# Folding the affine rows of three layer norms into the next block's modulation columns

### What is the reference?

```python
def layer_norm(x, g, b):
    mu = jnp.mean(x32, axis=-1, keepdims=True)
    var = jnp.mean(jnp.square(x32 - mu), axis=-1, keepdims=True)
    return (x32 - mu) * lax.rsqrt(var + LN_EPS) * g + b

def modulate(x, shift, scale):
    return x * (1.0 + scale) + shift

# layer 0: f = attention (windowed + latent), then f = moe
# layer 1: f = bidirectional S5 scan, then f = moe
x = layer_norm(alpha * x + gate * f(modulate(x, shift, scale)), g, b)   # four times
```

### What does the change do?

Three norms (behind mixer 0, MoE 0 and mixer 1; the last norm stays as it was) write only (t - mean) * rstd to X, in one VectorE pass for each request. Six small loads at the kernel's start bring g and b of these norms as columns. At the start of the next block VectorE folds them into the modulation columns: the scale column times g, and the shift column plus the old scale times b. The block loads g and b as rows too, and once the transposes have read a request's X, GpSimd brings X to the full norm by two passes of 128x1024, in place; the next norm waits for that. The rows lie in memory that is free at that time: the S5 taps' tile in MoE 0, a half of the S5 tile MF in mixer 1, and a tile of the expert ring in MoE 1, where SyncE then waits for GpSimd's fourth pass before it issues the loads of step 2. The folded norms no longer load g and b at their own end. Some semaphores are merged.

```diff
@@ -218,6 +218,8 @@
         G = sb("G", [P, 2, REQ, D])
         COL = sb("COL", [P, 4, REQ, KD])
         eps = sb("eps", [P, 2])
+        ln_columns = sb("ln_columns", [P, 3, 2, KD])
+        bias_scaled = sb("ln_bias_scaled", [P, REQ, KD])
         raw_tiles = sb("raw", [P, RING, SLOT])
         raw = [raw_tiles[:, i, :] for i in range(RING)]
         gate_rows = nc.dram_tensor("gate_rows", [DEPTH, NE, REQ * TOK], F32, kind="Internal").ap()
@@ -249,6 +256,39 @@
             links["dve"] += 1
             ins.then_inc(dve_link, 1)
             dve.wait_ge(dve_link, links["dve"])
+
+        def load_ln_columns(sp):
+            for n, (name, l) in enumerate(LN_BEFORE):
+                for i, part in enumerate(("_g", "_b")):
+                    sp.dma_start(ln_columns[:, n, i, :], t[name + part][l].rearrange("(p k) -> p k", k=KD)).then_inc(ln_columns_landed, 16)
+
+        def fold_affine(dve, n, s, columns_ready):
+
+            dve.wait_ge(ln_columns_landed, 96)
+            dve.wait_ge(*columns_ready)
+            gain, bias = [ln_columns[:, n, i, :].unsqueeze(1).to_broadcast([P, REQ, KD]) for i in range(2)]
+            dve_step(dve, dve.tensor_tensor(bias_scaled[:, :, :], COL[:, s + 1, :, :], bias, ALU.mult))
+            dve.tensor_tensor(COL[:, s + 1, :, :], COL[:, s + 1, :, :], gain, ALU.mult).then_inc(affine_folded, 1)
+            dve.tensor_tensor(COL[:, s, :, :], COL[:, s, :, :], bias_scaled[:, :, :], ALU.add).then_inc(affine_folded, 1)
+
+        def pool_step(pool, ins):
+
+            links["pool"] += 1
+            ins.then_inc(pool_link, 1)
+            pool.wait_ge(pool_link, links["pool"])
+
+        def load_gain_bias(sp, n, gb):
+            name, l = LN_BEFORE[n]
+            for i, part in enumerate(("_g", "_b")):
+                sp.dma_start(gb[:, i, :], t[name + part][l:l + 1, :].partition_broadcast(P)).then_inc(gain_bias_landed, 16)
+
+        def scale_back(pool, n, gb, turned):
+
+            pool.wait_ge(gain_bias_landed, 32 * n + 32)
+            for r in range(REQ):
+                pool.wait_ge(turned, 2 * r + 2)
+                pool_step(pool, pool.tensor_tensor(X[:, r, :], X[:, r, :], gb[:, 0, :], ALU.mult))
+                pool.tensor_tensor(X[:, r, :], X[:, r, :], gb[:, 1, :], ALU.add).then_inc(scaled_back, 1)
 
@@ -384,6 +428,8 @@
                     dve_step(dve, i)
 
                 def summed(r):
+                    if self.before is not None:
+                        dve.wait_ge(scaled_back, 2 * self.before + r + 1)
                     dve_step(dve, dve.scalar_tensor_tensor(self.tmp[:, r, :], X[:, r, :], ALPHA, self.tmp[:, r, :], ALU.mult, ALU.add,
                                                            accum_out=self.st[:, r, 0:1]))
                     dve.tensor_scalar(self.st[:, r, 1:2], self.st[:, r, 0:1], 1.0 / D, None, ALU.mult).then_inc(self.mean, 1)
@@ -396,27 +442,31 @@
                     dve_step(dve, dve.scalar_tensor_tensor(X[:, r, :], self.tmp[:, r, :], self.st[:, r, 1:2], self.gb[:, 0, :],
                                                            ALU.subtract, ALU.mult))
                     rstd(r)
-                    dve.scalar_tensor_tensor(X[:, r, :], X[:, r, :], self.rs[:, r, 1:2], self.gb[:, 1, :], ALU.mult, ALU.add).then_inc(self.done[r], 1)
-                dve.wait_ge(gate_landed[self.l][self.ffn], 32)
+                    dve.scalar_tensor_tensor(X[:, r, :], X[:, r, :], self.rs[:, r, 1:2], self.gb[:, 1, :], ALU.mult, ALU.add).then_inc(self.done, 1)
+                dve.wait_ge(gate_landed, 32 * (2 * self.l + self.ffn + 1))
                 gated(0)
                 summed(0)
                 gated(1)
                 summed(1)
-                dve.wait_ge(self.landed, 32)
                 dve.wait_ge(self.mean, 4)
-                scaled(0)
-                scaled(1)
-                for r in range(REQ):
-                    dve.wait_ge(self.done[r], 1)
+                if self.folded:
+                    for r in range(REQ):
+                        rstd(r)
+                        dve.tensor_scalar(X[:, r, :], self.tmp[:, r, :], self.st[:, r, 1:2], self.rs[:, r, 1:2],
+                                          ALU.subtract, ALU.mult).then_inc(self.done, 1)
+                else:
+                    dve.wait_ge(self.landed, 32)
+                    scaled(0)
+                    scaled(1)
+                dve.wait_ge(self.done, REQ)
 
             def scalar(self, act, between=None):
                 act.wait_ge(s_eps, 1)
                 act_step(act, act.activation(self.rs[:, 0, 3:4], eps[:, 0:1], ACT.Sqrt))
                 for r in range(REQ):
                     act.wait_ge(self.mean, 2 * r + 2)
-                    act.activation(PS[:, self.banks[2 * r]:self.banks[2 * r] + 2, :].rearrange("p b n -> p (b n)"), self.tmp[:, r, :], ACT.Square,
-                                   bias=self.st[:, r, 2:3], accum_out=self.mv[:, r, 0:1]).then_inc(self.var, 1)
-                    act.wait_ge(self.var, r + 1)
+                    act_step(act, act.activation(PS[:, self.banks[2 * r]:self.banks[2 * r] + 2, :].rearrange("p b n -> p (b n)"), self.tmp[:, r, :],
+                                                 ACT.Square, bias=self.st[:, r, 2:3], accum_out=self.mv[:, r, 0:1]))
                     act.activation(self.rs[:, r, 0:1], self.mv[:, r, 0:1], ACT.Sqrt, bias=eps[:, 0:1], scale=1.0 / D).then_inc(self.std, 1)
                     if r == 0 and between:
                         between(act)
@@ -915,6 +965,7 @@
                         mix0_slice(sp, 3)
                         for r, x in enumerate(("x_prompt", "x_sample")):
                             sp.dma_start(X[:, r, :], t[x][0]).then_inc(s_x, 16)
+                        load_ln_columns(sp)
                         for k in range(RING, KD):
                             sp.wait_ge(w_used, k - RING + 1)
                             mix0_slice(sp, k)
@@ -1382,7 +1433,7 @@
                     w_out.dve_between = lambda dve, b: parts.vector(dve) if b == 0 else None
                     w_out.pe_before = lambda pe, b: pe.wait_ge(part_ready, 4) if b == 2 else None
                     norm = Norm("ln_mix0", 0, 0, [4, 5, 6, 7], lambda e, r: e.wait_ge(w_out.mm, 8), scope, t["ln_mix_g"][0:1, :], t["ln_mix_b"][0:1, :],
-                                tmp=in0.merged)
+                                tmp=in0.merged, folded=True)
                     with nc.Block() as block:
                         @block.sync
                         def _(sp):
@@ -1549,6 +1600,8 @@
                 dve.memset(self.TM[:, 0:1], 0.0).then_inc(self.k_out, 1)
 
             def taps_out(self, dve, m):
+                if m == 0:
+                    dve.wait_ge(scaled_back, 2)
                 dve.wait_ge(self.k_mm, m + 1)
                 dve.tensor_copy(self.taps[:, :, m, :], PS[:, 3, 3 * P:4 * P].rearrange("p (s c) -> p s c", s=CH)[:, ::-1, :]).then_inc(self.k_out, 1)
 
@@ -1822,7 +1876,8 @@
                         HT = columns(spare[:, :])
                         xg = [sb(f"{n}gathered{i}", [P, KD, 2 * P], F32, scope) for i in range(2)]
                     shared = ring[shared_at]
-                    mod = Channels(n + "mod", 2, HT, (ffn1_columns if l else ffn0_columns, 64))
+                    mod = Channels(n + "mod", 2, HT, (affine_folded, 4 * l + 2))
+                    gb_before = (ring[9][:, D:3 * D] if l else taps[:, :, :, :].rearrange("p s a c -> p (s a c)")).rearrange("p (i d) -> p i d", i=2)
                     xh = sb(n + "x_high", [P, REQ, KD, P], F32R, scope)
                     xl = sb(n + "x_low", [P, REQ, KD, P], F32R, scope)
                     xf = xg[1][:, :, :].rearrange("p k t -> p (k t)").rearrange("p (r k t) -> p r k t", r=REQ, k=KD)
...
+                                tmp=rows_of(rest[0]), gb=rows_of(rest[1]), gate=gate_rows_of, small=route[:, R_TRI:R_TRI + 36],
+                                before=2 * l, folded=not l)
                     ups = lambda i, q: tile(i, q)[:, 0:2 * D].rearrange("p (a k f) -> p k a f", a=2, k=KD)
                     whole = lambda i: sets[i % before][:, :, :].rearrange("p q x -> p (q x)")
                     ups_from = lambda i, at: whole(i)[:, bass.ds(at, 2 * D)].rearrange("p (a k f) -> p k a f", a=2, k=KD)
...
+                            load_gain_bias(sp, 2 * l, gb_before)
                             self.load_down(sp, shared, t["sh_w_down"][l], s["shared_down_landed"])
                             if side:
                                 side.first(sp)
@@ -1895,6 +1952,8 @@
                             for i in range(1, steps):
                                 if l and i == 1:
                                     continue
+                                if l and i == 2:
+                                    sp.wait_ge(scaled_back, 6)
                                 g = self.base(i) - self.further(i)
                                 wait(sp, s["up"], i - before + 1)
                                 for q in range(self.further(i), 4):
...
```

(54 more changed lines are left out.)

### Where does the old version spend its time?

One profiled execution on the slowest core, in us unless ns is written; L12 is line 12 of the kernel. 1 busy time (PEld: TensorE's weight loads), 2 busy tenths in 40 slices (PEclk: granted clock), 3 DMA queues, 4 the chain that ended last, 5 costly groups with the idle time before them and its releaser, 6 DMA issues. The chain is left out here.

```text
span 1054.9 us, 23509 instructions
## 1 busy us (share of the span) xinstructions
PE 917.9 (87%) x9472; PEld 640.2 (61%) x9472; DVE 570.7 (54%) x1276; ACT 354.0 (34%) x778; POOL 235.5 (22%) x296
## 2 busy tenths in 40 slices
PE   4798898899998997999957784995899999999994
PEld 0686586756666554565537773894665665665652
DVE  7853444556665877777775156435533333333325
ACT  1444432433433322322234056434322322322322
POOL 3000000013323322332303024000043343343410
PEclk9899999999999998999996787998999999999997
DMA  9968299869999999999998889999589999999970
GB/s 361 373 254 296 111 362 397 311 264 397 407 407 404 405 411 407 348 393 407 407 410 280 265 338 379 350 394 407 199 316 374 406 390 372 400 378 393 398 267 40
DMA packets 112017, 366.02 MB, mean 347 GB/s; under 512 B 37532, under 2 KB 50432, under 8 KB 88488
## 3 DMA queue, kind: packets, MB, share of 16 engines
q1 hardware_dynamic: 70168, 314.59, 75.9%
q0 software_dynamic: 28208, 26.44, 7.7%
q10 hardware_dynamic: 13536, 23.50, 5.9%
HBM read 467.75 MB, written 21.36 MB: 464 GB/s over the span
## 5 line engine op out<-in xcount | busy, mean ns | idle before, releaser
L2126 DVE TENSOR_TENSOR moe_y_low<-PS,moe_y_high 128x512 fp32r<-128x512 f32 x112 | 76.9, 690 | 99.9 <-ACT moe_y_high L1953 99.9
L1953 ACT ACTIVATE moe_y_high<-PS 128x512 fp32r<-128x512 f32 x112 | 66.9, 597 | 166.2 <-PE PS L2310 166.2
L2181 PE MATMUL PS<-moe_slots,moe_x_high 128*128 128x256 f32 x448 | 115.2, 295 | 6.1 <-DVE moe_gathered L2074 1.6
L2181 PE MATMUL PS<-moe_slots,moe_x_low 128*128 128x256 f32 x448 | 109.5, 282 | 0.0
L2181 PEld LDWEIGHTS PS<-moe_slots,moe_x_high 128*128 128x128 f32 x448 | 85.1, 190 | 22.6 <-issue 14.8
L2218 PE MATMUL PS<-moe_y_high,moe_slotsT 128*128 128x512 f32 x224 | 95.7, 427 | 2.9 <-DVE moe_y_low L2126 2.9
L2218 PE MATMUL PS<-moe_y_low,moe_slotsT 128*128 128x512 f32 x224 | 90.4, 404 | 0.0
L2181 PEld LDWEIGHTS PS<-moe_slots,moe_x_low 128*128 128x128 f32 x448 | 85.5, 191 | 0.0
L1937 POOL DMA_INDIRECT raw<-in_exp_gate_up,moe_extra_rows x41 | 41.5, 1013 | 170.7 <-PE PS L2261 159.5
L1937 POOL DMA_INDIRECT raw<-in_exp_w_down,moe_extra_rows x41 | 41.3, 1007 | 142.2 <-PE PS L2310 84.7
L1937 POOL DMA_INDIRECT moe_tile<-in_exp_gate_up,moe_extra_rows x40 | 40.4, 1011 | 139.2 <-DVE moe_extra_sources L2106 119.8
(11 more groups left out here) (566 smaller groups left out, 1998.1 us busy)
## 6 DMA issues: line engine op xcount, KB each, us to landing
raw<-in_exp_gate_up SPq DMA_DIRECT2D x55, 1024.0 KB, 10.7
moe_tile<-in_exp_gate_up SPq DMA_DIRECT2D x52, 1024.0 KB, 9.2
raw<-in_exp_w_down SPq DMA_DIRECT2D x55, 512.0 KB, 7.4
moe_tile<-in_exp_w_down SPq DMA_DIRECT2D x52, 512.0 KB, 10.7
moe_tiles_ahead<-in_exp_gate_up SPq DMA_DIRECT2D x21, 1024.0 KB, 8.0
part_slices<-in_ada_w SPq DMA_DIRECT2D x30, 512.0 KB, 7.7
G<-in_ada_w SPq DMA_DIRECT2D x26, 512.0 KB, 10.3
moe_tiles_ahead<-in_exp_w_down SPq DMA_DIRECT2D x21, 512.0 KB, 7.4
```

The costliest lines, as they stand in the source:

```text
L1953: copy = lambda o, i: act.activation(o, i, ACT.Copy)
L2126: tt(Yl[:, at], PS[:, h, :], Yh[:, at].bitcast(F32), ALU.subtract).then_inc(s["y_low"], 1)
L2181: mm = pe.matmul(out, x[:, r, 2 * c + j, :], S[p % 2][:, r, :], start=(r == 0 and h == 0), stop=(r == 1 and h == 1), skip_group_check=True)
```

### What were the times without the change?

| | value |
|---|---|
| time, median of 3 runs | 1055.03 us (1053.06 to 1056.06) |
| span of the profiled execution | 1054.9 us |
| busy: PE, DVE, ACT, POOL | 917.9, 570.7, 354.0, 235.5 us |
| norm of mixer 0: first L396 starts, last L399 ends, next transposes start | 176.6, 182.1, 183.7 us |
| norm of MoE 0: first L396 starts, last L399 ends, next block's first load issue | 549.7, 555.2, 557.0 us |
| norm of mixer 1: first L396 starts, last L399 ends, next transposes start | 725.7, 731.3, 731.9 us |
| MoE 1, mean busy share of the DMA engines 732 to 745, 745 to 757, 757 to 775, 775 to 800 us | 0.89, 0.47, 0.54, 0.99 |
| MoE 1, PE busy in 800 to 900 us | 100.0 of 100 us |
| mixer 0's start, DMA share 0 to 15, 15 to 30, 30 to 40 us | 0.83, 1.02, 0.97 |
| DMA queue q10: packets, share of 16 engines' span | 13536, 5.9% |

### Did it help?

Slower: a run takes 0.72% more time than it did.

The changed kernel takes 1063.72 us (median of 6 runs, 1058.54 to 1066.81), the kernel before 1053.03 us in the same comparison (6 runs, 1050.88 to 1056.06). The ratio is 1.0072, with a 95% interval of 1.0045 to 1.0098: it is slower by 0.7%, not faster by 0.5%. The two medians lie 10.7 us apart, which is 1.0% and a little outside that interval, so the loss is known as 0.7 to 1.0%. The forecast was 1049.4 us in a range of 1045.5 to 1054.5 us.

What follows compares the result with a forecast made beforehand. Where the change acts, the prediction took VectorE's tail in front of a barrier as the bound. Norms' gain less VectorE slowing and column loads, 8.1 - 1.0 - 1.5 = 5.6 us, gave 1049.4 us, range 1045.5 to 1054.5 us.

Steps and rivals of the forecast that it cites:

- The failed step: GpSimd's four passes in each of three blocks: 1 us allowed in all for VectorE slowed beside them.
- A norm with one VectorE pass for each request: Three norms ahead of barriers: 0.69 us a pass, not 1.28; gains 2.1, 3.0 and 3.0 us, sum 8.1 us.
- GpSimd's passes: In three blocks: four passes of about 3 us each, 12 us a block, by GpSimd's 128x256 row of 0.73 us.
- The fold: At the next block's start: three tiny VectorE operations, hidden behind the first four transposes.
- The forecast's own sum: Norms' gain less VectorE's slowing and the column loads: 8.1 - 1.0 - 1.5 = 5.6 us faster.
- The passes end before GpSimd's own next work: In each of three blocks: GpSimd's four passes, 12 us a block, finish before GpSimd's own next work.
- The small column loads at the start: Six loads of 128 packets ahead of a weight load TensorE awaits: at most 3.5 us, taken as 1.5 us.
- The held loads of MoE 1: MoE 1's held loads of step 2 find engines at half load at 745 to 775 us; no cost in the sum.
- The way to the slower side: GpSimd's passes twice as long, MoE 1's step 2 waiting for weights, small packets 3.5 us: about 1059 us; slower by over 0.3%: 0.10.

### Why was the prediction wrong?

**The main cause: GpSimd's new passes hold up VectorE instructions on the path.** The failed step is the term for this. The forecast had GpSimd's twelve passes of 128x1024 (four in each of three blocks, to bring X to the full norm) as free but for 1.0 us in all for VectorE slowed beside them. They cost about 13.5 us. With the passes alone taken out, so that X stays without g and b where the next norm adds it, and with all loads, folds and waits left in, the kernel took 1051.52 us against 1055.88 us before, a ratio of 0.9944 (0.9921 to 0.9967); the full change took 1063.72 us against 1053.03 us, a ratio of 1.0072 (1.0045 to 1.0098). The converse agrees: four such passes in each of the three blocks, put into the kernel before with only the semaphores that they need, made it slower by 0.91% (1066.42 us against 1055.88 us), and nine of these twelve passes took only 1.9 to 2.1 us.

The mechanism is in the trace of the changed kernel. A VectorE instruction that reads two tiles of SBUF and a GpSimd pass take turns, a whole instruction at a time. In MoE 0 the two slot instructions of 128x256 (tables that TensorE's first gathering matmul needs) took 0.76 us together before and 4.73 us now. The low part of the second request's modulated tokens (what their rounded high part leaves out), which the same matmul needs, took 1.22 us before and 3.35 us now, and ended 1.07 us behind the end of GpSimd's pass. TensorE waited 6.49 us for them where it had waited 0.38 us; in MoE 1 it waited 5.60 us. GpSimd is held up in turn, as the two timelines of the changed kernel in mixer 1 show, VectorE first:

```profile
579.75 4.41 DVE L528 TENSOR_TENSOR s_splits<-raw,s_splits 128x2048 fp32r<-128x2048 f32 x1 [1.58 <-ACT s_splits L516]
584.08 2.59 DVE L2740 COPY s_u_reversed<-s_u 128x512 f32<-128x512 f32 x1
...
579.64 2.37 POOL L291 TENSOR_TENSOR X<-X,s_inside 128x1024 f32<-128x1024 f32 x1
581.97 4.42 POOL L290 TENSOR_TENSOR X<-X,s_inside 128x1024 f32<-128x1024 f32 x1
```

The same two VectorE instructions in the kernel before:

```profile
579.38 2.29 DVE L478 TENSOR_TENSOR s_splits<-raw,s_splits 128x2048 fp32r<-128x2048 f32 x1 [1.58 <-ACT s_splits L466]
581.59 0.42 DVE L2674 COPY s_u_reversed<-s_u 128x512 f32<-128x512 f32 x1
```

In the changed kernel the first of the two passes shown ends at 582.01 us, and VectorE's split, 2.29 us when alone, ends 2.15 us later, at 584.16 us. GpSimd's next pass, 2.4 us when alone, ends 2.23 us after that, at 586.39 us, and the copy of VectorE (0.42 us when alone) 0.28 us after that. Here no lost time is shown for it: with such passes added to the kernel before, mixer 1 took 161.8 us for 164.4 us before.

The Trainium skill, "SBUF — State Buffer", section "Who interferes with whom", says that a VectorE instruction with two SBUF inputs contends with a GpSimd instruction that reads SBUF, and one with at most one SBUF input outside the two-port modes does not; its section "SBUF: two separate sides" calls the shared ports an exclusive lock for the whole instruction. The trace agrees: the instruction just ahead of the slots, with one operand in PSUM, kept its 0.29 us beside a pass; the slots and the low part, with two SBUF operands, did not keep their times. In these traces the price of a collision is the rest of a 2.4 us pass for each VectorE instruction, however short it is: the two slot instructions of MoE 0 took 2.25 and 2.55 us one by one, and the low part behind them met the next pass.

**The steps that held.** A norm with one VectorE pass for each request instead of two was forecast to take 0.69 us a pass and to save 2.1, 3.0 and 3.0 us in the three norms; it took 0.81 us a pass and saved 2.4, 3.1 and 3.1 us, 8.5 us for 8.1. GpSimd's passes were forecast at about 3 us each; ten of the twelve took 2.35 to 2.52 us, and the other two, 2.90 and 4.42 us, ran into VectorE instructions. The fold took 0.17 to 0.18 us an instruction, three of them, ahead of the modulation, and ScalarE did not wait for it. Without the passes the kernel was 5.9 us faster than before, by the ratio. The forecast's own sum without its 1.0 us for the passes gives 8.1 - 1.5 = 6.6 us. That this is near is in part luck: the norms saved 0.4 us more and the column loads cost less than forecast, while about 2 us, by difference, went where the forecast had put nothing.

**"The passes end before GpSimd's own next work" was true and beside the point.** GpSimd's next work in MoE 0 came at 225.5 us, the last pass ended at 205.9 us. The forecast did not ask when the passes would start and what VectorE does then. They started when their rows had landed, 11 us behind the transposes, at 195.6 us, and ran for 10 us. The timeline of before shows what lies there: between the routing mask and the first gathering matmul VectorE runs the slots and both low parts, and TensorE waits for the last of them. Passes that start at once behind the transposes were not tried.

**The small column loads at the start.** They were forecast to cost 1.5 us. The first transposes began at 28.1 and 28.2 us in the two traces without them and at 28.4 to 28.9 us in the five with them, so about 0.5 us by these executions. At the sum of norm 0 the difference is lost among the executions: 172.3 and 174.3 us without them, 172.8 to 174.5 us with them.

**The held loads of MoE 1** (SyncE holds the experts' weights of step 2 until GpSimd has done with the rows) cost nothing that shows, as forecast: SyncE went on with its expert loads at 757.5 us for 733.6 us, and from the first gathering matmul to the last norm it was 291.25 us for 291.13 us.

**What the forecast put at nothing on the loads' side.** A part of the shorter norms goes into a wait for the next block's weights: TensorE waited 1.34 us for the shared expert's weights at the start of MoE 1 in the changed kernel, and 1.88 us with neither passes nor row loads in it; before, it did not wait. And the row loads, which come at the start of a block now, have a price. The forecast gave no term for them. In the kernel without passes, dropping the row loads and SyncE's waits as well took the ratio from 0.9944 to 0.9904 (1046.69 us against 1056.28 us before), some 4 us. In the changed kernel, dropping only the row loads and adding a constant row in each pass took it from 1.0072 to 1.0026 (1058.90 us against 1056.28 us). The intervals overlap or touch in both pairs, so the size is loose. Where in the blocks these microseconds lie, and how much of them the kernel before paid too for the same rows at its blocks' ends, stays open.

**The way to the slower side** that the forecast named was not the one taken. It had passes of twice the forecast length, which delay step 2's loads until TensorE waits, and small packets at 3.5 us, and so about 1059 us. But the passes were no longer than forecast, and TensorE did not wait for step 2. The loss came by the term that the forecast had at 1 us.

### What carries over to other kernels?

Work moved to an idle GpSimd was not free here, because VectorE had instructions with two SBUF operands on the path in that time: a 2.4 us pass added most of its length to each 0.4 us instruction that met it. Before moving such work, list VectorE's instructions in the stretch by operands and by who waits for them, find out when the moved work will start (here its loads decided that), and put it where VectorE reads PSUM or where nobody waits. The folded norms with their rows loaded and without the passes were worth some 5.9 us, and 10.1 us with the rows not loaded either; a better place for the passes was not tried.

### What did the runs show of the hardware that was not expected?

- The collision is mutual and goes by whole instructions: two instructions of 128x256 with 0.76 us together took 4.73 us on VectorE, and a pass of 2.4 us became 4.42 us on GpSimd beside a split of 128x2048.
- A copy with one SBUF input suffers as well: 128x512, 0.42 us alone, took 2.59 us behind a pass. The Trainium skill, "SBUF — State Buffer", section "Who interferes with whom", counts copies that enter a two-port mode among those that contend. The trace agrees as to the contention; no run here shows the mode.
- GpSimd's add with a broadcast column as second input took 1.89 to 1.96 us for 128x1024 when undisturbed, with a full row 2.35 to 2.46 us; beside the shorter passes VectorE's slots took less too (3.36 for 4.73 us).
- After the 6.5 us wait in MoE 0 TensorE's matmuls of 128x256 took 0.41 us for 0.28 us at first; the mean granted clock over 205 to 215 us was 0.66 after the change and 1.00 before. In MoE 1 the mean granted clock over 745 to 775 us was 0.89 after the change and 1.00 before, a part of the stretch at 1.2 instead of 2.4 GHz behind a wait of 5.6 us, and yet the stretch from there to the norm was longer by only 0.9 us in MoE 0 and 0.1 us in MoE 1.
